# The last feed-forward of a two-block model with token-major results: hidden activations stationary, down weights moving, norm and store by block of tokens

**Profile.** One profiled execution on the slowest core, in us unless ns is written; L12 is line 12 of the kernel. 1 busy time (PEld: TensorE's weight loads), 2 busy tenths in 40 slices (PEclk: granted clock), 3 DMA queues, 4 the chain that ended last, 5 costly groups with the idle time before them and its releaser, 6 DMA issues.

```text
span 1964.0 us, 25435 instructions
## 1 busy us (share of the span) xinstructions
PE 1935.7 (99%) x9496; PEld 1564.5 (80%) x9496; DVE 1136.6 (58%) x1733; ACT 755.6 (38%) x1297; POOL 391.6 (20%) x342
## 2 busy tenths in 40 slices
PE   8999999999999999999999999999999999999998
PEld 6885678888887788888878987777677888888887
DVE  7667667666667656444465356666646564444444
ACT  7436433233325222222342244557756342222224
POOL 3001049999200596000000011101011000000000
PEclk9999999999999999999999999999999999999999
DMA  6321246666432565333345343333236322323231
GB/s 169 97 50 44 65 150 204 203 196 211 126 96 65 165 199 161 95 97 95 96 125 140 95 136 113 113 97 119 81 113 218 105 78 86 107 85 107 85 107 53
DMA packets 275182, 233.31 MB, mean 119 GB/s; under 512 B 16719, under 2 KB 248530, under 8 KB 274688
## 3 DMA queue, kind: packets, MB, share of 16 engines
q1 hardware_dynamic: 255792, 166.29, 28.9%
q0 software_dynamic: 17872, 61.60, 10.0%
q10 hardware_dynamic: 1440, 4.40, 1.0%
HBM read 215.14 MB, written 12.58 MB: 116 GB/s over the span
## 4 chain that ended last, share of the span: by engine, by line
PE 93%; DVE 3%; ACT 2%; issue 1%; DMA 0%; POOL 0%; SPq 0%; DVEq 0%; ACTq 0%
PE bank L1188 26%; PE bank L1190 26%; PE bank L1189 26%; PE bank L1194 2%; PE bank L1195 2%; PE bank L1748 1%; PE bank L1768 1%; PE bank L1650 1%; PE bank L1414 1%; PE bank L1900 1%; PE bank L1917 1%; PE bank L1253 1%; DVE wlo L2001 0%; PE bank L1462 0%; PE bank L1759 0%
## 5 line engine op out<-in xcount | busy, mean ns | idle before, releaser
L1188 PE MATMUL bank<-xhi,whi 128*128 128x512 f32 x1651 | 654.6, 396 | 0.1
L1190 PE MATMUL bank<-xhi,wlo 128*128 128x512 f32 x1651 | 644.4, 390 | 0.0
L1189 PE MATMUL bank<-xlo,whi 128*128 128x512 f32 x1651 | 642.9, 389 | 0.0
L2001 DVE TENSOR_TENSOR wlo<-stage,whi 128x1024 fp32r<-128x1024 f32 x309 | 400.4, 1307 | 196.6 <-ACT whi L586 196.3
L586 ACT ACTIVATE whi<-stage 128x1024 fp32r<-128x1024 f32 x309 | 321.4, 1051 | 402.0 <-PE bank L1190 369.4
L1188 PEld LDWEIGHTS bank<-xhi,whi 128*128 128x128 f32 x1651 | 310.2, 188 | 69.4 <-issue 5.2
L1190 PEld LDWEIGHTS bank<-xhi,wlo 128*128 128x128 f32 x1651 | 309.8, 188 | 67.0
L1189 PEld LDWEIGHTS bank<-xlo,whi 128*128 128x128 f32 x1651 | 310.3, 188 | 62.3
L2409 DVE SCALAR_TENSOR_TENSOR H<-bank,sc,H 128x512 f32<-128x512 f32 x304 | 218.5, 747 | 79.1 <-PE bank L1190 77.4
L1188 PE MATMUL bank<-hidhi,whi 128*128 128x512 f32 x554 | 218.2, 394 | 0.2 <-DVE hidlo L2007 0.2
L1190 PE MATMUL bank<-hidhi,wlo 128*128 128x512 f32 x554 | 217.3, 392 | 0.0
(11 more groups left out here) (461 smaller groups left out, 2056.7 us busy)
## 6 DMA issues: line engine op xcount, KB each, us to landing
arena<-in_w_ada POOLq DMA_DIRECT2D x72, 512.0 KB, 4.0
stage<-in_w_in SPq DMA_DIRECT2D x71, 512.0 KB, 3.9
stage<-in_w_ff SPq DMA_DIRECT2D x64, 512.0 KB, 4.7
stage<-in_w_gate SPq DMA_DIRECT2D x44, 512.0 KB, 4.5
stage<-in_w_up SPq DMA_DIRECT2D x44, 512.0 KB, 3.9
stage<-in_w_down SPq DMA_DIRECT2D x44, 512.0 KB, 4.0
stage<-in_w_proj_a SPq DMA_DIRECT2D x8, 512.0 KB, 5.3
stage<-in_w_proj_b SPq DMA_DIRECT2D x8, 512.0 KB, 4.8
```

What stands on the lines that cost most here:

```text
L1188: mm(out, sh, mh, start=start, stop=False, **kw)
L1189: mm(out, sh, ml, start=False, stop=False, **kw)
L1190: return mm(out, sl, mh, start=False, stop=stop, **kw)
L2001: V.tensor_tensor(wlo[:, static % SPLITS, :], stage[:, static % STAGES, :], whi[:, static % SPLITS, :].bitcast(F32), ALU.subtract).then_in ...
```

**Timings so far.**

| | us |
|---|---|
| median of 3 runs | 1967.46 |
| lowest to highest | 1964.45 to 1968.41 |
| span of the profiled execution | 1964.0 |
| PE busy in the span | 1935.7 (99%) |
| DVE busy | 1136.6 (58%) |
| ACT busy | 755.6 (38%) |
| POOL busy | 391.6 (20%) |
| share of PE in the chain that ended last | 93% |

**Computes.**

```python
def rmsnorm_2(x, g):
    x32 = x.astype(jnp.float32)
    y = x32 * lax.rsqrt(jnp.mean(x32 * x32, axis=-1, keepdims=True) + EPS_2)
    return (y * g.astype(jnp.float32)).astype(x.dtype)

def swiglu(u, w_gate, w_up, w_down):
    return (jax.nn.silu(u @ w_gate) * (u @ w_up)) @ w_down
...
        u = modulate(rmsnorm_2(h, g_ff2[l]), sh3, sc3)
        h = h + FFN_RES * gt3[:, None, :] * swiglu(u, w2_gate[l], w2_up[l], w2_down[l])
    return rmsnorm_2(h, g_final)
```

**Change tried.** In FFB the 128x128 blocks of `hidhi` and `hidlo` become the stationary operands and 512 columns of the down weights move, so that a bank holds 128 tokens by 512 features. The gate, which now lies along the free axis, is multiplied into the down weights in their stage slot by GpSimd before ScalarE rounds them; it is brought to all partitions through a row in DRAM. The residual is transposed by TensorE into the banks ahead of the first group's down products (four banks in the gap of the norm ahead of FFB, where some idle products stood, four between the down products), and VectorE copies the banks in the first group and adds them in the others. In the last group the banks are taken token block by token block; for each block ScalarE squares and sums along the row, VectorE and ScalarE make the reciprocal root, VectorE finishes the first 512 features, GpSimd and ScalarE the other 512, and the two halves are stored from two queues. The transposes and sums over partitions at the end are gone. Several semaphores that were raised once are merged into `dve_once` and `pe_once`, with counts in their order of use; those hunks are left out here.

```diff
+        gate_row = nc.dram_tensor("gate_row", (1, D), F32, kind="Internal").ap()
...
+        def sums_bank(k):
+            return bank[2 if k == 5 else 7]
+
+        def spread_bank(k):
+            return bank[3 if k == 5 else 6]
...
-        weighted, yss = [tl(16 + k) for k in range(KT)], small[:, 0:16]
-        ybank = lambda i: (i + 4) % 8
+        y_rows, yss = [[tl(2 * b + d) for d in range(2)] for b in range(NB)], small[:, 0:24]
+        gate_b, gain_b = tl(40, 2), tl(24, 2)
+        gained, y_sq = [tl(8 + b) for b in range(NB)], [tl(16 + n) for n in range(KT)]
+
+        def in_rows(x, last=False):
+
+            return divmod(x, 2) if last else (x % NB, x // NB)
...
-                sp.wait_ge(s("y_second"), b + 1)
-                sp.dma_start(out[0, b * P:(b + 1) * P, :], tl(2 * b, 2)).then_inc(s("y_stored"), 16)
-            sp.wait_ge(s("y_stored"), 16 * NB)
+                sp.dma_start(out[0, b * P:(b + 1) * P, 0:T], y_rows[b][0]).then_inc(s("y_stored"), 16)
+            sp.wait_ge(s("y_stored"), 16 * 2 * NB)
...
-                wait_landed(act, c, static)
+                if scaled is None:
+                    wait_landed(act, c, static)
+                else:
+                    act.wait_ge(s("down_scaled"), scaled)
...
-            for kt in range(KT):
-                if kt == 0:
-                    A_(small[:, 255:256], eps[:, 1:2], ACT.Sqrt)
-                square(6, kt)
-                A_(weighted[kt], H[:, kt, :], ACT.Copy, scale=pc("g_final_2", kt)).then_inc(s("y_weighted"), 1)
-            act.wait_ge(s("sq_used"), STD_NO[6] - 1)
-            A_(yss[:, 0:4], bank[3][:, 0:NB], ACT.Sqrt, scale=1.0 / D, bias=eps[:, 1:2]).then_inc(s("std_ready"), 1)
-            act.wait_ge(s("y_rstd"), 1)
+                ffn2_group(g, C_FFB, HID0["FFB"], lambda j: (C_FFB + 6 * g + j + AHEAD,), scaled=True)
+
+            A_(small[:, 255:256], eps[:, 1:2], ACT.Sqrt)
             for b in range(NB):
-                act.wait_ge(s("y_t"), b + 1)
-                A_(tl(2 * b), bank[ybank(b)][:, :], ACT.Copy, scale=yss[:, 4 + b:5 + b]).then_inc(s("y_first"), 1)
+                for d in range(2):
+                    act.wait_ge(H_added, H_base["FFB"] + 8 * (G_FF2 - 1) + 2 * b + d + 1)
+                    A_(y_sq[2 * b + d], y_rows[b][d], ACT.Square, accum_out=yss[:, 2 * b + d:2 * b + d + 1]).then_inc(s("y_squares"), 1)
+                act.wait_ge(s("y_mean"), b + 1)
+                A_(yss[:, 12 + b:13 + b], yss[:, 8 + b:9 + b], ACT.Sqrt, scale=1.0 / D, bias=eps[:, 1:2]).then_inc(s("std_ready"), 1)
+                act.wait_ge(s("y_rstd"), b + 1)
+                act.wait_ge(s("y_gained"), b + 1)
+                A_(y_rows[b][1], gained[b], ACT.Copy, scale=yss[:, 16 + b:17 + b]).then_inc(s("y_second"), 1)
+                act.wait_ge(s("y_second"), b + 1)
+                act.dma_start(out[0, b * P:(b + 1) * P, T:D], y_rows[b][1]).then_inc(s("y_stored"), 16)
...
-            def norm(k, free, out=bank[7]):
-
+            def norm(k, free, between=None):
+
+                out = sums_bank(k)
                 for semaphore, value in free:
                     pe.wait_ge(semaphore, value)
                 for n, kt in enumerate((0, KT - 1) if k in (1, 5) else (KT - 1, 0)):
-                    if n and k in (1, 5):
+                    if n and k == 1:
                         idle_products(1, 5)
+                    if n and k == 5:
+                        between()
...
+            def turn_residual(x):
+
+                b, d = in_rows(x)
+                for q in range(4):
+                    mm(bank[(4 + x) % 8][:, q * P:(q + 1) * P], H[:, 4 * d + q, b * P:(b + 1) * P], ident[:, :], is_transpose=True,
+                       start=(q == 0), stop=False, skip_group_check=True)
+
+            def rows_down(g, first, static, last):
+
+                c0, st = g * 6 + (C_FFB + 4), static + 4
+
+                def part(j, x):
+
+                    b, d = in_rows(x, last)
+                    out = bank[(4 + x) % 8][:, :]
+                    wh, wl = (v[:, (st + j) % SPLITS, d * T:(d + 1) * T] for v in (whi, wlo))
+                    hh, hl = (v[:, j, b * P:(b + 1) * P] for v in (hidhi, hidlo))
+                    mm(out, hh, wh, start=(j == 0 and not first), stop=False, skip_group_check=first)
+                    mm(out, hh, wl, start=False, stop=False, skip_group_check=first)
+                    if x == 0:
+                        pe.wait_ge(hid_ready, g * 2 + (HID0["FFB"] + j + 1))
+                    ins = mm(out, hl, wh, start=False, stop=(j == 1), skip_group_check=first)
+                    if j == 1:
+                        ins.then_inc(chunk_done if x == KT - 1 else acc_done, 1)
+                    elif x == KT - 1:
+                        ins.then_inc(chunk_done, 1)
+
+                for j in range(2):
+                    pe.wait_ge(hid_rounded, g * 2 + (HID0["FFB"] + j + 1))
+                    wait_split(c0 + j)
+                    for x in range(4):
+                        if j == 0 and not first:
+                            pe.wait_ge(H_added, g * 8 + (H_base["FFB"] - 8 + x + 1))
+                        part(j, x)
+                for x in range(4, KT):
+                    if first:
+                        turn_residual(x)
+                    for j in range(2):
+                        part(j, x)
+
...
-            norm(5, [])
-            idle_products(2)
+            norm(5, [], lambda: (turn_residual(0), turn_residual(1)))
+            turn_residual(2)
+            turn_residual(3)
             spread(5)
-            idle_products(3)
-            ffn_group(0, C_FFB, 6, H_base["FFB"], HID0["FFB"], True, 10, C_FFB)
-            with pe.Fori(0, (G_FF2 - 1) // 2) as i:
+            idle_products(3, 1)
+            ffn_group(0, C_FFB, 6, H_base["FFB"], HID0["FFB"], True, 10, C_FFB,
+                      before_third=lambda: pe.wait_ge(s("u_ready"), 8 * split_seq[5] + KT), in_rows_last=False)
+            with pe.Fori(0, (G_FF2 - 3) // 2) as i:
                 for m in range(2):
-                    ffn_group(i * 2 + (1 + m), C_FFB, 6, H_base["FFB"], HID0["FFB"], False, None, C_FFB + 6 + 6 * m)
-
-            def y_turn(i, q):
-
-                half, b = divmod(i, NB)
-                return nc.tensor.transpose(bank[ybank(i)][:, q * P:(q + 1) * P], weighted[4 * half + q][:, b * P:(b + 1) * P], ident[:, :])
-
-            pe.wait_ge(H_added, norm_H[6] + 4)
-            for i in range(NB):
-                for q in range(4):
-                    if i == 0:
-                        pe.wait_ge(s("y_weighted"), q + 1)
-                    ins = y_turn(i, q)
-                ins.then_inc(s("y_t"), 1)
-            pe.wait_ge(H_added, norm_H[6] + KT)
-            for q in range(3):
-                pe.wait_ge(s("y_weighted"), 5 + q)
-                for i in range(NB, 2 * NB - 1):
-                    y_turn(i, q)
-            norm(6, [], bank[3])
-            pe.wait_ge(s("y_weighted"), KT)
-            for i in range(NB, 2 * NB - 1):
-                y_turn(i, 3).then_inc(s("y_t"), 1)
-            pe.wait_ge(s("std_ready"), STD_NO[6])
-            for q in range(4):
-                ins = y_turn(2 * NB - 1, q)
-            ins.then_inc(s("y_t"), 1)
+                    ffn_group(i * 2 + (1 + m), C_FFB, 6, H_base["FFB"], HID0["FFB"], False, None, C_FFB + 6 + 6 * m, in_rows_last=False)
+            for g in range(G_FF2 - 2, G_FF2):
+                ffn_group(g, C_FFB, 6, H_base["FFB"], HID0["FFB"], False, None, C_FFB + 6 * g, in_rows_last=(g == G_FF2 - 1))
...
+            def add_rows(g, x, first=False, last=False):
+
+                if x < KT - 1:
+                    dve.wait_ge(acc_done, g * 7 + (acc0[C_FFB] + x + 1))
+                else:
+                    dve.wait_ge(chunk_done, g * 6 + (C_FFB + 6))
+                b, d = in_rows(x, last)
+                src, dst = bank[(4 + x) % 8][:, :], y_rows[b][d]
+                ins = V.tensor_copy(dst, src) if first else V.tensor_tensor(dst, src, dst, ALU.add)
+                ins.then_inc(H_added, 1)
...
+            def rows_group(g, chunk, first=False):
+
+                def adds():
+                    for x in range(KT):
+                        add_rows(g, x, first)
+                    lo(*chunk(5))
+
+                ffn_group(g, C_FFB, 6, None, chunk, adds=adds)
+
+            rows_group(0, lambda j: (C_FFB + j + AHEAD,), True)
...
+            def last_rows():
+
+                for b in range(NB):
+                    for d in range(2):
+                        add_rows(G_FF2 - 1, 2 * b + d, last=True)
+                    dve.wait_ge(s("y_squares"), 2 * b + 2)
+                    V.tensor_tensor(yss[:, 8 + b:9 + b], yss[:, 2 * b:2 * b + 1], yss[:, 2 * b + 1:2 * b + 2], ALU.add)\
+                        .then_inc(s("y_mean"), 1)
+                    dve.wait_ge(s("std_ready"), STD_NO[6] + b)
+                    V.reciprocal(yss[:, 16 + b:17 + b], yss[:, 12 + b:13 + b]).then_inc(s("y_rstd"), 1)
```

(114 more changed lines are left out.)

35 lines of the change are left out of this document (17 added, 18 removed).

**Predicted.** The prediction took FFB to be bound by TensorE. It set +2.2 us of added transposes against -2.1 us behind the last product, called that no change, and forecast 1967.5 us, range 1963.8 to 1971.5.

**Outcome.** The edit hardly moved the run time (+0.21%).

| | before | with the change |
|---|---|---|
| median, us | 1966.24 (13 runs) | 1970.36 (13 runs) |
| lowest to highest, us | 1964.45 to 1968.41 | 1968.12 to 1973.30 |
| span of the profiled execution, us | 1964.0 | 1968.6 |

The ratio is 1.0021, with a 95% interval of 1.0014 to 1.0029: 0.14% to 0.29% slower, small but clear of noise. The time lies in the range given.

The account below looks back on a forecast made before the run.

Parts of the forecast that it names:

- The 144 matmuls of a group keep their shapes: FFB's 11 groups on TensorE: same count and shapes, 0.228 us per matmul, so the groups should cost the same.
- Sixteen transposes of the residual between the first group's down products: TensorE in FFB's first group: 16 added transposes at 0.116 us each, adding 1.9 us.
- The gap of the norm: TensorE ahead of FFB's first matmul: eight transposes replace one idle product, adding about 0.3 us.
- GpSimd's scaling counts for nothing in the groups: FFB's groups: scaling two down chunks takes about 2 x 2.7 us of 33 us per group, counted as no cost.
- The tail: Behind FFB's last product: 0.8 us gained on the last rows and about 1.3 us on the stores, 2.1 us removed.
- A block's serial chain: Each token block behind the last products: serial work between engines, about 3.6 us with hops, including a 0.15 us small add.
- The strongest way to slower: Token blocks at the end: six handoffs each cost 0.2 us more, chain grows 4.8 us, time 1972.3 us; slower overall 0.14.
- No change: Whole kernel: +2.2 and -2.1 us cancel, so the time stays the same; chance 0.72.

**Why the prediction was right in its range and wrong in its sum.**

The main cause: the change gives TensorE, which sets the pace from FFB's first matmul to its last product, 3.7 us more to do there (364.46 us instead of 360.79), of which the residual's 16 transposes between the first group's down products are 1.8 us and the slower down products 1.9 us; the work behind the last product, which was to pay for it, became only 0.5 us shorter. With the old roles and without those transposes, and everything else of the change kept, the kernel took 1965.55 us against 1965.47 before (ratio 0.9997, 0.9988 to 1.0007).

- *The 144 matmuls of a group keep their shapes, "so those groups should cost the same".* This step failed. The shapes are the same, but with hidden activations stationary the down products start every 233.4 ns instead of 229.2 (the pitch, from start to start), back to back in both cases: 0.2 us in each of 11 groups. With the roles put back alone the pitch was 229.2 ns; with the products in another order, or with tiles of the normalised input moving instead of the weights, it stayed at 233.4.
- *Sixteen transposes of the residual between the first group's down products, at 0.116 us each, +1.9 us.* Right: four times 0.44 us.
- *The gap of the norm, from the output projection's last matmul to FFB's first: +0.3 us, eight transposes for one idle product.* Near in size (+0.38), by luck. Sixteen transposes stand there for three idle products, and they did not set the gap: TensorE waited 1.14 us behind them for VectorE. GpSimd's scaling of the first two chunks held up VectorE's two-input work (a split took 2.99 us instead of 1.23, the norm's products 1.80 instead of 0.76), and without the scaling the gap was 1.3 us shorter. Against it, TensorE's granted clock was 1.00 over a stretch that had 0.76 before, and the passes that spread the norm took 1.13 us instead of 2.08. That was the clock of two single executions: with the down products in another order and the gap left alone the clock fell there too, and the gap was 9.05 us. At like clock the gap is about 1.3 us longer by these traces, an estimate.
- *GpSimd's scaling counts for nothing in the groups.* Right: FFB took 364.46 us with and without it. It counted ahead of them.
- *The tail, -2.1 us: 0.8 us by the work on the last rows, 1.3 us by the stores.* This term failed: it measured -0.5 us. The last rows were ready 8.5 us after the last product's start, against 8.1 before. A block's serial chain was put at 3.6 us and took 3.87, since the 128x1 add of the two sums, put at 0.15 us, took 0.55 to 0.60. It waited for GpSimd's product with the final gain; without that product the add took 0.16 us and a block 3.47 us. The Trainium skill says this in "SBUF — State Buffer", section "Who interferes with whom": a VectorE instruction with two SBUF inputs contends with a GpSimd instruction that reads SBUF. The trace agrees: the add ended within 0.02 us of GpSimd's product. The stores did gain, 1.9 us by SyncE's wait for them, but the end of the kernel then waited 0.95 us more for GpSimd's closing drain, which ended 5.23 us after its last product. Without that product the end came 10.0 us after the last matmul instead of 12.6.
- *The strongest way to slower: each of six handoffs between engines in a block costs 0.2 us more than counted.* It pointed to the right place, but one step of a block was at fault, by 0.4 us, and the larger loss lay in the matmuls.

So the sum of +0.1 us should have been +3.5 by the same terms, or about +4.5 with the gap at like clock; the medians say +4.1 (2.8 to 5.7). The range of 1963.8 to 1971.5 held the time because it allowed for errors of this size, not because a term foresaw the loss. No change was called the likeliest outcome, and 0.21% slower is close to it, but the loss is clear of noise.

**What to carry to other kernels.**

Where one engine is busy for 98% of the span, what was put on it was paid in full here, and an exchange of roles between stationary and moving operand was not free although every shape stayed: read the distance between matmul starts, not their durations. Before work is moved to an idle GpSimd, look at which two-input VectorE instructions run beside it, tiny ones on a serial chain above all, and at when it will close: GpSimd's drain ended 5.2 us after its last product here, later than the stores. A tail that goes block by block is only as short as its serial chain per block, once that is longer than the time in which the blocks arrive: 3.87 us against 2.8 here.

**What the runs showed of the hardware.**

The distance between the starts of matmuls of 128x128 by 512 columns differed with the operands: 227 ns in the gate and up products, 229.2 with weight blocks stationary against hidden activations, 233.4 with blocks of the hidden activations stationary, whichever of two kinds of tile moved. A 128x1 VectorE add beside a GpSimd product of 128x512 took 0.56 us instead of 0.16. GpSimd's closing drain ended 5.23 us after its last product in all seven kernels that have the new GpSimd work; where that product lay in the last token block the span ended 0.24 us after the drain, and SyncE, which waited for the stores, had closed 0.93 us before it. In the norm ahead of FFB, with sixteen 128x128 transposes in place of three idle products, the granted clock was 1.00 from 1583 to 1590 us, where it had been 0.76; with the same transposes and another order of the down products it was 0.51 from 1589.9 to 1593.4. So the transposes alone do not decide it, and no run took them away from there alone.
